# Keys turned by DMA in the slots; tokens fed feature-major and adaLN outputs summed on VectorE in the lead

**Profiler page.** How to read it: one execution, slowest core, us unless ns; L and a number is a source line. 1 busy time by engine, 2 the same in 40 slices (tenths; PEclk the granted TensorE clock), 3 DMA queues, 4 the chain that set the end, 5 groups by cost and what they waited for, 6 DMA issues and landing times.

```text
span 1059.7 us, 23051 instructions; the slowest of 8 cores (1056.1 to 1059.7 us)
## 1 busy us (share of the span) xinstructions
PE 972.2 (92%) x7312; PEld 591.9 (56%) x7312; DVE 674.2 (64%) x1184; ACT 583.0 (55%) x953; POOL 405.4 (38%) x549
## 2 busy tenths in 40 slices
PE   6987888888789999999999999999999999899996
PEld 6975666666644545555555555555555555444442
DVE  0025666666655568777787777877878778644443
ACT  2235666663345556766766666666666666422222
POOL 0242122230003236446355454554545546434432
PEclk9988999999989999999999999999999999899999
DMA  8869637630040003204105014022032023613332
GB/s 271 244 100 226 137 97 149 135 81 2 2 125 35 1 1 56 37 1 71 22 1 91 2 20 72 2 43 49 2 51 41 2 41 52 148 57 139 130 153 100
DMA packets 27877, 79.13 MB, mean 75 GB/s; under 512 B 2672, under 2 KB 2672, under 8 KB 26736
## 3 DMA queue, kind: packets, MB, share of 16 engines
q0 software_dynamic: 14800, 29.36, 18.1%
q1 hardware_dynamic: 12960, 48.29, 13.7%
HBM read 98.62 MB, written 8.39 MB: 101 GB/s over the span
## 4 chain that ended last, share of the span: by engine, by line
PE 57%; DVE 19%; issue 12%; POOL 5%; DMA 2%; ACT 2%; DVEq 1%; SPq 0%; POOLq 0%; ACTq 0%
PE pb L610 20%; PE pb L752 10%; PE pb L280 6%; PE pb L720 5%; PE pb L209 5%; DVE s_kh L949 4%; DVE s_W L383 4%; PE pb L202 3%; DVE s_UG L926 3%; DVE s_acc L959 2%; POOL s_qh L1133 2%; DMA s_xt<-x_own 2%; POOL s_SpG L1111 1%; DVE s_acc L962 1%; PE pb L244 1%
## 5 line engine op out<-in xcount | busy, mean ns | idle before, releaser
L610 PE MATMUL pb<-s_hT_own,s_wh 128*128 128x512 bf16 x1024 | 243.6, 382 | 1.2 <-DVE s_cgt L979 0.9
L610 PE MATMUL pb<-s_hT_own,s_wc 128*128 128x512 bf16 x1024 | 238.5, 381 | 2.1 <-DVE s_gate_bc L973 1.8
L610 PEld LDWEIGHTS pb<-s_hT_own,s_wc 128*128 128x128 bf16 x1024 | 96.1, 98 | 113.7 <-issue 15.2
L610 PEld LDWEIGHTS pb<-s_hT_own,s_wh 128*128 128x128 bf16 x1024 | 96.7, 98 | 103.1 <-issue 5.4
L1166 POOL TENSOR_SCALAR s_acc<-s_u,s_convw 128x512 f32<-128x512 f32 x32 | 29.9, 933 | 214.5 <-DVE s_u L1020 214.5
L752 PE MATMUL pb<-s_hT_own,s_ymixT 128*128 128x512 bf16 x384 | 89.7, 383 | 1.9 <-POOL s_ymixT L1123 1.2
L802 ACT ACT_TABLE_LOAD x32 | 41.1, 1283 | 87.2 <-PE pb L610 87.2
L339 ACT ACTIVATE s_W<-pb 128x512 f32<-128x512 f32 (+1 forms) x48 | 25.2, 526 | 77.1 <-DVE s_W L383 42.4
L752 PEld LDWEIGHTS pb<-s_hT_own,s_ymixT 128*128 128x128 bf16 x384 | 38.0, 99 | 49.0 <-issue 4.9
L912 DVE SCALAR_TENSOR_TENSOR s_UF<-s_UF,s_rF,pb 128x128 f32<-128x128 f32 x120 | 41.7, 347 | 35.8 <-POOL s_SpF L1098 19.3
L720 PEld LDWEIGHTS pb<-s_wh,s_hT_own 128*128 128x128 bf16 x1024 | 59.9, 98 | 7.5
(11 more groups left out here) (156 smaller groups left out, 2016.9 us busy)
## 6 DMA issues: line engine op xcount, KB each, us to landing
s_wh<-w_hd POOLq DMA_DIRECT2D x8, 1280.0 KB, 12.7
s_W<-w_ss SPq DMA_DIRECT2D x8, 1024.0 KB, 9.6
s_xt<-x_pre SPq DMA_DIRECT2D x16, 512.0 KB, 12.3
s_xt<-x_own SPq DMA_DIRECT2D x16, 512.0 KB, 7.7
s_wc<-w_cv POOLq DMA_DIRECT2D x8, 1024.0 KB, 10.9
s_wc<-x_own SPq DMA_DIRECT2D x11, 512.0 KB, 3.3
out<-s_wc SPq DMA_DIRECT2D x11, 512.0 KB, 2.7
s_wpa<-w_pa POOLq DMA_DIRECT2D x8, 512.0 KB, 15.8
```

The source lines that it names most:

```text
L610: mm = e.matmul(bank[:, :], lhsT=w[:, j, :], rhs=hT_own[:, b, j, :], start=(j == 0), stop=(j == KD - 1))
```

**Old kernel.**

| what | value |
|---|---|
| median of 3 runs (lowest to highest) | 1061.58 us (1061.24 to 1196.38) |
| span of the profiled execution, slowest core | 1059.7 us (its own cores 1056.1 to 1059.7) |
| TensorE busy | 972.2 us, 92% of the span |
| VectorE, ScalarE, GpSimd busy | 674.2, 583.0, 405.4 us |
| share of the chain of waits by engine | TensorE 57%, VectorE 19%, issue 12%, GpSimd 5%, DMA 2% |
| granted TensorE clock, mean by die | 0.982 and 0.983 of full speed |
| DMA share and TensorE busy, 0 to 40 us | 0.81, and 31.65 of 40 us |
| DMA share, TensorE busy and clock, 62 to 105 us | 0.93, 34.69 of 43 us, 0.80 |
| first projection of the jobs, last of the jobs' work | about 69 us, about 300 us |

**Reference program.**

```python
def chunk_scan(q, k, v, logf, s0):
    """S_t = diag(f_t) S_{t-1} + k_t v_t^T, o_t = S_t^T q_t, chunkwise."""
...
def hgrn_prep(p_hg, lb_f, lb_b):
    q, i, zf, zb = [p_hg[..., j * HG_WIDTH:(j + 1) * HG_WIDTH].astype(jnp.float32) for j in range(4)]
    f_f = lb_f + (1.0 - lb_f) * jax.nn.sigmoid(zf)
    f_b = lb_b + (1.0 - lb_b) * jax.nn.sigmoid(zb)
    return (to_heads(q), to_heads(i), to_heads(1.0 - f_f), to_heads(jnp.log(f_f)),
            to_heads(1.0 - f_b), to_heads(jnp.log(f_b)))

def hgrn_out(o, gate, onorm_w, dtype):
    o = o * lax.rsqrt(jnp.mean(o * o, axis=-1, keepdims=True) + EPS) * onorm_w.astype(jnp.float32)
    return from_heads(o).astype(dtype) * jax.nn.silu(gate)
...
def conv_branch(p_cv, w, grid):
    h, bg, cg, gate = [p_cv[..., j * CONV_WIDTH:(j + 1) * CONV_WIDTH] for j in range(4)]
    u = cg * h
    ...                                  # v = conv3 of u with w, in rows of GRID_W
    return bg * v * jax.nn.silu(gate)

def reference(x, c, ctx, c_ctx, norm_w, w_ada, b_ada, w_in, ...):     # DEPTH = 1
    shift, scale, gate = jnp.split(jax.nn.silu(c) @ w_ada[l] + b_ada[l], 3, axis=-1)
    shift_c, scale_c, gate_c = jnp.split(jax.nn.silu(c_ctx) @ w_ada[l] + b_ada[l], 3, axis=-1)
    h = rmsnorm(x, norm_w[l]) * (1.0 + scale[:, None]) + shift[:, None]
    hc = rmsnorm(xc, norm_w[l]) * (1.0 + scale_c) + shift_c
    p = h @ w_in[l]
    pc = hc @ w_in[l, :, :HG_COLS]
...
    oc, s_f, s_b = bidir_scan(qc, kcf, kcb, vc, gcf, gcb, s0, s0)      # context: only its end states are used
    o, _, _ = bidir_scan(q, kf, kb, v, gf, gb, s_f, s_b)
    y = jnp.concatenate([hgrn_out(o, ...), conv_branch(p[..., HG_COLS:], ...)], axis=-1) @ w_out[l]
    x = x + gate[:, None] * y
    return rmsnorm(x, final_norm_w)
```

**Change tried.**

- The tokens come from the host in feature-major order, so nothing transposes them. ScalarE squares them feature by feature, TensorE sums the squares over features with a matrix of ones, ScalarE makes the reciprocal root, VectorE and GpSimd multiply, and GpSimd applies scale and shift (ScalarE for the first block).
- VectorE computes the adaLN outputs as products with a broadcast conditioning vector and a running sum, the weights lying output by output. The context's part is done during the jobs. Owned block 0 is prepared in slots 0 to 2, no longer in the jobs.
- In the jobs ScalarE copies the values out of PSUM, where VectorE did.
- In the slots both key transposes are DMA transposes issued by SyncE; each direction's outer product has a PSUM bank of its own. SiLU is one activation instead of a sigmoid and a product. The forget gates come from tanh with a scale and shift on GpSimd, which also forms the keys' factor. The query projection comes last in the slot, and VectorE multiplies it from PSUM; GpSimd did that from a copy.
- The output gate is summed on GpSimd, one weight piece per slot, and brought across partitions by two matmuls in slot 10.

The core of the diff:

```diff
-        preps = [("pre", 3), ("pre", 2), ("own", 3), ("pre", 1), ("own", 2), ("pre", 0), ("own", 1), ("ctx", 0), ("own", 0)]
...
+        preps = [("pre", 3), ("pre", 2), ("pre", 1), ("own", 3), ("pre", 0), ("ctx", 0), ("own", 2), ("own", 1)]
...
+            def ssq(p, j):
+                N = cols(p)
+                if j == 0 and p > 0:
+                    e.wait_ge(S["a_ln"], p)
+                e.wait_ge(S["a_sqx"], KD * p + j + 1)
+                e.matmul(pb[7][:, 0:N], lhsT=ones_b[:], rhs=sqx[j % 2][:, 0:N], start=(j == 0), stop=(j == KD - 1)).then_inc(S["p_sq"], 1)
+            e.wait_ge(S["g_const"], 7)
+            for j in range(KD):
+                ssq(0, j)
...
                 e.wait_ge(S["v_kt"], n + 1)
-                e.wait_ge(S["v_v"], vidx(n) + 1)
+                e.wait_ge(S["a_vt"], vidx(n) + 1)
...
-                for p, j in xT_groups(n):
-                    if j == 0:
-                        e.wait_ge(S["g_xs"], tile0[p] + prep_tiles[p])
-                    if j % 2 == 0:
-                        e.wait_ge(S["a_ev"], 4 * p + j // 2)
-                    else:
-                        e.wait_ge(S["v_ev"], 4 * p + j // 2)
-                    xT(p, j, pb[6 + j % 2])
+                for p, j in at_job(sq_jobs, n - 1):
+                    ssq(p, j)
                 if own:
                     if vidx(n) > 0:
-                        e.wait_ge(S["v_v"], vidx(n))
+                        e.wait_ge(S["a_vt"], vidx(n))
...
+            def squares(p, j):
+                N = cols(p)
+                i = KD * p + j
+                e.wait_ge(S[f"d_x{4 * (p % 2) + j // 2}"], 16 * (p // 2 + 1))
+                if i >= 2:
+                    e.wait_ge(S["p_sq"], i - 1)
+                e.activation(out=sqx[j % 2][:, 0:N], in_=xt[p % 2][:, j, 0:N], func=AF.Square).then_inc(S["a_sqx"], 1)
 
             def rstds(p):
-                c0, c1 = tile0[p], tile0[p] + prep_tiles[p]
-                e.wait_ge(S["a_sqx"], c1)
-                e.activation(out=rstd[:, c0:c1], in_=ssq[:, c0:c1], func=AF.Ln, scale=1.0 / D, bias=EPS).then_inc(S["a_ln"], 1)
+                N = cols(p)
+                e.wait_ge(S["p_sq"], KD * (p + 1))
+                if p > 0:
+                    e.wait_ge(S["v_mu"], KD // 2 * p)
+                    e.wait_ge(S["g_mu"], KD // 2 * p)
+                e.activation(out=rx[:, 0:N], in_=pb[7][:, 0:N], func=AF.Ln, scale=1.0 / D, bias=EPS).then_inc(S["a_ln"], 1)
                 e.wait_ge(S["a_ln"], p + 1)
-                e.activation(out=rstd[:, c0:c1], in_=rstd[:, c0:c1], func=AF.Exp, scale=-0.5).then_inc(S["a_rstd"], 1)
-
-            def evict(p, j, bank):
-                which, N = evict_args(p, j)
-                e.wait_ge(S["p_xT"], KD * p + j + 1)
-                e.activation(out=hT_dest(p, j), in_=bank[:, 0:N], func=AF.Identity,
-                             scale=gvec[:, j, which:which + 1], bias=modsb[:, j, which:which + 1]).then_inc(S["a_ev"], 1)
-            e.wait_ge(S["d_c"], 16)
-            e.activation(out=csg[:], in_=cv[:], func=AF.Sigmoid).then_inc(S["a_c"], 1)
+                e.activation(out=rx[:, 0:N], in_=rx[:, 0:N], func=AF.Exp, scale=-0.5).then_inc(S["a_rstd"], 1)
+
+            e.wait_ge(S["d_cb"], 16)
+            e.activation(out=cs[:, 0, :], in_=cs[:, 0, :], func=AF.Silu).then_inc(S["a_cs"], 1)
+            for j in range(KD):
+                squares(0, j)
+            rstds(0)
+            e.wait_ge(S["v_nb"], 1)
+            for j in range(KD):
+                e.wait_ge(S["v_md"], 2 * j + 2)
+                e.activation(out=gvec[:, j, 0:1], in_=modr[:, 0, j, 0:1], func=AF.Identity, scale=normw[:, j:j + 1], bias=nb[:, j:j + 1]).then_inc(S["a_gv"], 1)
+                e.activation(out=modsb[:, j, 0:1], in_=modr[:, 1, j, 0:1], func=AF.Identity, bias=badafm[:, j:j + 1], scale=1.0).then_inc(S["a_gv"], 1)
+                e.wait_ge(S["a_gv"], 2 * j + 2)
+                if j % 2 == 0:
...
+                for p, j in at_job(sq_jobs, n):
+                    squares(p, j)
+                if own:
+                    i = vidx(n)
+                    e.wait_ge(S["p_v"], i + 1)
+                    if i >= 3:
+                        e.wait_ge(S["p_P"], last_job(i - 3) + 1)
+                    e.activation(out=vt[i % 3][:, 0:N // 128, :], in_=pb[2][:, 0:N].rearrange("p (a b) -> p a b", b=128), func=AF.Copy).then_inc(S["a_vt"], 1)
...
+            def mult(p, j):
+                N = cols(p)
+                e.wait_ge(S["a_rstd"], p + 1)
+                e.tensor_tensor(out=xt[p % 2][:, j, 0:N], in0=xt[p % 2][:, j, 0:N], in1=rx[:, 0:N], op=ALU.mult).then_inc(S["v_mu"], 1)
+
+            def modulation(j, a, w):
+                e.wait_ge(S[f"d_ss{j}"], 16)
+                e.wait_ge(S["a_cs"], w + 1)
+                i = 2 * j + a + 2 * KD * w
+                if i > 0:
+                    e.wait_ge(S["v_md"], i)
+                e.scalar_tensor_tensor(out=junk, in0=piece[j][:, a, :], scalar=1.0, in1=cs[:, w, :], op0=ALU.mult, op1=ALU.mult,
+                                       accum_out=modr[:, a, j, w:w + 1]).then_inc(S["v_md"], 1)
...
+            def affine(p, j):
...
+                e.tensor_scalar(out=hT_dest(p, j), in0=xt[p % 2][:, j, 0:N], scalar1=gvec[:, j, which:which + 1], scalar2=modsb[:, j, which:which + 1],
+                                op0=ALU.mult, op1=ALU.add).then_inc(S["g_ev"], 1)
...
-                kinds = [("gt", m)] * CV + [("g", n)] * P1 + [("z0", n)] * P1 + [("z1", n)] * P1 + [("q", n)] * P1 + \
-                    [("h", m)] * CV + [("v", n)] * P1 + [("cg", m)] * CV + [("one", t)] * (t >= 0) + [("bg", m)] * CV
+                kinds = [("gt", m)] * CV + [("g", n)] * P1 + [("z0", n)] * P1 + [("z1", n)] * P1 + [("h", m)] * CV + \
+                    [("cg", m)] * CV + [("v", n)] * P1 + [("one", t)] * (t >= 0) + [("bg", m)] * CV + [("q", n)] * P1
+                if s == S_GA:
+                    kinds += [("ga", hf) for hf in range(NHALF)]
...
-            def keysT(s, n, t):
-                if s > 1:
-                    e.wait_ge(S["a_kt"], s - 1)
-                if t >= 0:
-                    e.wait_ge(S["v_k"], 2 * unit_of(t) + 2)
-                    for x in range(4):
-                        c = 4 * blk2(t) + x
-                        tr = e.transpose(out=KT[:, x * 128:(x + 1) * 128], in_=kh[:, 1 - dF(t // 4), c * 128:(c + 1) * 128], identity=ident_b[:])
-                if n < U1:
-                    e.wait_ge(S["v_k"], 2 * n + 1)
-                    for x in range(4):
-                        c = 4 * blk1(n) + x
-                        tr = e.transpose(out=KT[:, (4 + x) * 128:(5 + x) * 128], in_=kh[:, dF(n // 4), c * 128:(c + 1) * 128], identity=ident_b[:])
-            def outer_G(n, t):
-                e.wait_ge(S["a_kt"], t + 4)
-                e.wait_ge(S["v_UF"], min(4 * n, 4 * U1))
+            def proj_v(n, w, b):
+                bank = take_bank(e, "v", n)
                 for x in range(4):
-                    mm = e.matmul(PP[:, x * 128:(x + 1) * 128], lhsT=kt[:, x, :], rhs=vh[:, 4 * blk2(t) + x, :], start=True, stop=True)
+                    for j in range(KD):
+                        mm = e.matmul(bank[:, x * 128:(x + 1) * 128], lhsT=hT_own[:, b, j, x * 128:(x + 1) * 128],
+                                      rhs=w[:, 4, j, :], start=(j == 0), stop=(j == KD - 1))
+                mm.then_inc(S["p_v2"], 1)
+
+            def outer_G(t):
+                e.wait_ge(S["d_kG"], 16 * (t + 1))
+                e.wait_ge(S["a_v"], unit_of(t) + 1)
+                if t > 0:
+                    e.wait_ge(S["v_UG"], 4 * t)
+                for x in range(4):
+                    mm = e.matmul(PPG[:, x * 128:(x + 1) * 128], lhsT=ktG[:, x, :], rhs=vh[:, 4 * blk2(t) + x, :], start=True, stop=True)
                 mm.then_inc(S["p_PG"], 1)
 
-            def outer_F(n, t):
-                e.wait_ge(S["a_kt"], n + 1)
+            def outer_F(n):
+                e.wait_ge(S["d_kF"], 16 * (n + 1))
                 e.wait_ge(S["a_v"], n + 1)
-                if t >= 0:
-                    e.wait_ge(S["v_UG"], 4 * t + 4)
                 if n > 0:
                     e.wait_ge(S["v_UF"], 4 * n)
                 for x in range(4):
-                    mm = e.matmul(PP[:, x * 128:(x + 1) * 128], lhsT=kt[:, 4 + x, :], rhs=vh[:, 4 * blk1(n) + x, :], start=True, stop=True)
+                    mm = e.matmul(PPF[:, x * 128:(x + 1) * 128], lhsT=ktF[:, x, :], rhs=vh[:, 4 * blk1(n) + x, :], start=True, stop=True)
                 mm.then_inc(S["p_PF"], 1)
 
             def scores(t, p):
                 e.wait_ge(S["v_k"], 2 * unit_of(t) + 2)
-                e.wait_ge(S["g_q"], 2 * unit_of(t) + 2)
+                e.wait_ge(S["v_q"], 2 * unit_of(t) + 2)
                 if t > 0:
                     e.wait_ge(S["v_m"], 2 * t + p - 1)
                 for x in range(2):
             def sumsq(t):
                 bank = take_bank(e, "one", t)
                 e.wait_ge(S["a_sq"], t + 1)
```

(158 more changed lines are left out.)

575 lines of the change are left out of this document (261 added, 314 removed).

**After the run.** The edit cost 12.7% of the run time.

| | before | after |
|---|---|---|
| median, us | 1102.08 of 4 runs (lowest 1061.24) | 1196.14 of 4 runs |
| ratio after to before | | 1.1273, 95% interval 1.1235 to 1.1312 |
| lead and jobs, start to the first slot | 301.9 us | 316.6 us |
| slots | 626.7 us | 743.7 us |
| tail | 131.1 us | 139.8 us |

The change made the kernel 12.7% slower, some 135 us on 1061. The stages are read from the first projection of the slots and of the tail in the slowest core's trace. In some executions the cores of one die run together at a lower clock, and the ratios leave those executions out.

What follows compares the result with a forecast made beforehand. TensorE was taken to set the pace in the slots and DMA to bound the lead. Slots 51 - 9, lead and jobs 32 + 3 made 77 us, about 70 believed: 991 us, 8 in 10 between 958 and 1035.

Steps and rivals of the forecast that it cites:

- the other direction's keys might be waited for: Slots: transpose pairs over about 10 us hold TensorE 5 us in each of 32 slots, about 1150 us; slower 0.11.
- 8 to 10 us in the sum: Slots: time taken back from the gain for VectorE's load and for waits on the turned keys.
- what leaves TensorE's queue is worth its full time in the slots: Slots: work leaving TensorE gains its full time while other engines keep up, about 51 us after added work.
- the shared bank: Slots: with a bank per direction, the first-direction product's 17.0 us wait for the other's state updates should go.
- the limit that the prediction feared: Slots: VectorE stays near 15.5 us a slot, now of some 17.8.
- GpSimd has room for the output gate: Slots: gate matmuls leave TensorE, 14.2 us, two float32 gate matmuls come; no term for GpSimd's work.
- The jobs, 32 us of gain forecast: Lead and jobs: token transposes of 33.5 us become about 14 us of products; half of VectorE's 25.2 us wait returns.
- The lead bound by DMA: Lead: same weights and tokens must come in, DMA share already 0.93 between 62 and 105 us.
- ScalarE waiting in order for the second block's tokens: Lead: ScalarE's first job waits for tokens asked for only after the fifth weight piece; 3 us counted for the lead.
- The tail, for which nothing was counted: Tail: no gain or loss was counted.
- the 77 us that the prediction counted: Whole kernel: total gain by the rows, 51 - 9 + 32 + 3 us, of which about 70 was believed.

**Why the prediction was wrong.**

It forecast 991 us, faster; the kernel took 1196 us, slower. The main cause is where the second DMA transpose of a slot stands, the one of the other direction's keys. In two slots of four it is issued about half a microsecond behind the load of the next weights, and TensorE wants its result as the third thing of the next slot. Giving that direction a second buffer and turning it a slot earlier, with nothing else changed, brought the kernel to 1103.6 us, as far as leaving out the transposes altogether (1104.0 us): 92 of the 135 us lost. With the weight loads of the slots cut to about a tenth and the transposes in place it took 1112 to 1118 us.

- **That the other direction's keys might be waited for.** The prediction named this as the strongest way to end slower, a pair of transposes of over 10 us, a hold of 5 us in all 32 slots, about 1150 us, and gave slower a chance of 0.11. The mechanism was the right one; what failed is the weight given to it, 8 to 10 us in the sum of which this was a part. The trace of the changed kernel shows transposes of 2.4 us alone and of up to 13.7 us behind weights, and 15 waits of 4.7 us at the mean (70.1 us), all but 0.8 us of it in slots with a load of weights. The Trainium skill says in "DMA: Bandwidth & Descriptors", section "Queues, rings and completion order", that each DMA engine takes whole packets in turn from the rings that have work for it; the trace fits that, with 10 us for a transpose issued half a microsecond after a weight load and 2.4 us for one alone. The trace of the kernel before had what was needed to ask the question: the two loads of a head took 12.7 and 10.9 us to land there, and one of the two went out in half of the slots.

```profile
s_wh<-w_hd POOLq DMA_DIRECT2D x8, 1280.0 KB, 12.7
s_wc<-w_cv POOLq DMA_DIRECT2D x8, 1024.0 KB, 10.9
```

- **What a wait costs.** The sum took a wait at its length. In the slot of 27.1 us TensorE idled 7.4 us, and the same matmuls then took 19.7 us of busy time at a mean clock of 0.87 of full, against 18.05 us at full clock: the wait of one slot costs another 1.6 us at 1.2 GHz.
- **That what leaves TensorE's queue is worth its full time in the slots** (transposes, gate matmuls and the shared bank, 51 us). Two things were wrong here. The key transposes were counted at the busy time of their groups, 24.8 us or 0.78 us a slot; but the groups overlap in the rows, four transposes are busy for 0.39 us and the next instruction starts 0.22 us after them, so they held TensorE for some 0.44 us a slot. Its busy time in an undisturbed slot fell to 18.05 us from 18.4 (0.97 of the 19.0 us of a slot). And the 0.5 us a slot that TensorE had waited for the other direction's state updates were not won: in their place stand waits for ScalarE's squares (0.45 us in most slots) and for VectorE's product `u` (0.36 us), so the slot takes 18.7 us against 19.0. The new order puts the query projection last, so the bank of the convolution's projection `cg` must be free for the projection `bg`, and the product `u` that frees it stands behind four scans in VectorE's queue. Moving `u` ahead of two of the scans, with the keys turned early, gave 19 us, some 13 of them in the ten slots where GpSimd slows the scans. VectorE itself was not the limit that the prediction feared: it was busy for 12.6 of the 18.7 us, not for 15.5.
- **That GpSimd has room for the output gate.** It had, but VectorE's scans had not: beside the 1024-wide float32 work of GpSimd two of the four scans of a slot, 260 elements each, took 1.5 and 2.8 us against 0.68 without, and two such slots took 24.2 and 23.3 us against 18.8. Leaving the pieces out gave 19 us. The prediction took the 14.2 us of gate matmuls as gained and counted for what replaced them only two matmuls, nothing for GpSimd's work. The Trainium skill says in "GPSIMD Engine Reference", section "Key points", that GpSimd shares its SBUF interfaces with VectorE and contends with VectorE instructions that have two inputs in SBUF; the scan has two, and the trace agrees.
- **The jobs, 32 us of gain forecast, 15 us of loss measured.** The undisturbed job did become shorter, 4.4 us against 5.65. But every prepared block brings one job of 10 to 13 us: VectorE's queue stands at the first product with the reciprocal root until ScalarE, at the end of the same job, has made it (7 waits, 40.8 us), and the scan and the copy of the turned keys, for which TensorE waits 44 us, stand behind it. Moving these products a job later took 28 us off that wait and gave about 11 us.
- **The lead bound by DMA, and ScalarE waiting in order for the second block's tokens.** This held for both. The first job starts at 45 us in place of 70, ScalarE then waits 17.9 us for those tokens, and job 8 starts at 121.3 us against 120.1 before; the 3 us counted were a loss of 1.
- **The tail, for which nothing was counted,** took 8.7 us more. Here the transpose does not stand behind a load but ahead of loads: the last one waits in SyncE's queue for the outer product before it, until 1099.0 us in the changed kernel, and the loads of the residual's rows wait behind it. TensorE then waits 10.5 us, and the chain of waits leads back from there to such a load, issued at 1100.3 us. With the slots' weight loads cut the tail took as long (139.7 us); with the transposes early, where the second buffer frees the last one sooner, it took 128 us, 3 less than before.

```profile
1098.73 0.24 PE pb L652 x4
1099.04 1.19 SPq L1274
1100.33 5.73 DMA s_wc<-x_res
```

By the measured ratios the place of the transposes is worth 92 us, the gate pieces 19 and the jobs 11, in all 122 of the 135 us lost; the last two are known to some 8 us. Each was measured by itself, and that they add is argued. The 19 us of `u`, measured on top of the early transposes, cannot be added in full: some 13 of them come from the same slots as those of the gate pieces. Even with the whole loss undone, the 77 us that the prediction counted would still be missing. Not settled is what else holds the first slots: with no keys to wait for, the slots as a whole took 655 us, 28 more than before, though a slot from the middle is 0.3 us shorter. The gate pieces account for about 19 of that, and the late block 0 was not tried.

**What to carry to other kernels.**

A DMA on the path needs its place in the queue costed, not only its size: ask what other DMA is issued just before it (and what is queued behind it on the engine that issues it), how long that one takes, and how soon the result is wanted. If the data is ready a stage earlier, a second buffer buys the whole wait. Before work is moved from a full engine to one with room, follow the ring of buffers through the engine's queue in its new order: at 67% busy VectorE still had TensorE waiting in every slot, and a wait put at the head of its queue held everything behind it. Before two waits are compared across runs, count the records of the instructions around them: here 28 missing ones made a wait of 0.36 us look like 1.2.

**What the runs showed of the hardware.**

- A DMA transpose of 128x512 bf16 within SBUF landed 2.4 us after its issue when alone, 9.5 to 13.7 us after it behind a 1280 KB weight load and 8.5 to 11.7 us behind one of 1024 KB; its issue kept SyncE for 1.19 us. Issued half a microsecond ahead of such a load, two transposes were never waited for.
- Beside GpSimd work on 128x1024 float32 rows, VectorE's scans of 260 elements took 1.5 and 2.8 us and ended 0.55 to 0.57 us after the GpSimd instruction did; without it they took 0.68 us. The scalar_tensor_tensor reading one input from PSUM had a mean of 345 ns in the same slots.
- In the slots with waits for keys of 3.7 to 8.9 us the mean granted clock of the slot was 0.77 to 0.93 of full, and 1.00 in the twelve slots without such a wait from 585 us on. Two earlier slots whose longest wait was 2.6 us had 0.91 and 0.93.
